# Where the conditioning products sit inside the first layer's attention

## The chip, the cores and the metric

One core of one Trainium2 chip runs the whole program. The metric is the device time of one execution in microseconds (us), lower is better; the figure compared is the median of the runs.

## The reference, cut to what matters

A two-layer backbone works on 256 latent tokens and 256 context tokens of width 1024. Each layer computes six conditioning vectors (shift, scale and gate for the token mixers, shift, scale and gate for the experts) from a conditioning vector `c` for the latents and `c_ctx` for the context:

```python
silu_c, silu_cc = silu(c), silu(c_ctx)
for l in range(2):
    need_ctx = l < 1
    mod  = silu_c  @ w_mod[l] + b_mod[l]      # 1024 -> 6 * 1024
    modc = silu_cc @ w_mod[l] + b_mod[l]
    sh_a, sc_a, gt_a, sh_f, sc_f, gt_f = split(mod, 6)
    h, hc = modln(x, g_attn[l], sh_a, sc_a), modln(xc, ...)
    y, yc = token_mixers(h, hc, ...)          # conv, neighbourhood attention, window attention
    x = x + gt_a * y
    h2 = modln(x, g_ffn[l], sh_f, sc_f)
    ...                                       # experts; the context only in layer 0
return rmsnorm(x, g_final)
```

Both attentions have six heads. A latent query reads 256 latent and 256 context keys in one softmax, a context query the 256 context keys alone. In layer 1 the context has no queries, since nothing reads its result.

## The kernel before, in words

**Order of a layer.** TensorE (PE) runs, in program order: the input projection, the attention, the merge (gates and branch projections), the output projection, the router and then the experts. All weights come through a ring of six 1 MB slots in SBUF, in the order of one list, `weight_stream`; SyncE issues the load of entry j once entry j - 6 has been read (`released`, `load`).

**Conditioning products.** One of the six vectors of a layer is a product with a 1024 x 1024 piece of `w_mod`, cut in four chunks of one ring slot each. `mod(l, sec, j2)` on PE multiplies one chunk: eight matmuls at L891, which the trace counts as 16. The four chunks of a section add up in PSUM bank 7, and `mod_add` on VectorE (DVE) then adds the bias (L1732) and, for section 4, a second instruction with the norm's weights (L1736). GpSimd (POOL) sends the rows out and back broadcast (`rows_out`, `rows_in`), to be used in the output projection and later. Three sections, 2, 4 and 3 in this order, which is twelve chunks, are computed inside the attention of either layer.

**The attention** is a pipeline of steps, one head each (`STEPS`). Layer 0 has 24: twelve heads with latent queries (called latent steps), then twelve with context queries (context steps). Layer 1 has the twelve latent steps alone. For step s:

- PE computes the scores against the latent keys (`scores`, part 0, latent steps only) and the context keys (part 1) at L1032, for two steps at a time.
- DVE adds bias or mask while it evicts the latent part (L1925), ScalarE (ACT) copies the context part (L1532), DVE takes the row maximum (L1956, `negmax`), ACT the exponential (L1514), DVE divides (L1947, L1949).
- PE transposes the probabilities (`turn_p`, L1047); DVE (L1941) and ACT (L1523) evict them; PE multiplies with the values for two steps at a time (`attend`, L1062); ACT evicts (L1540).

The order on PE is written out by hand. One turn of its loop, numbered s, holds for odd s: part 0 of the scores of s + 1, `attend` of s - 3, `turn_p` of s - 1, part 1 of the scores of s + 1; for even s only `turn_p` of s - 1; and either ends with the chunks of `mod_chunks(l, s - 1)`. DVE's loop has `mod_add` of a section whose fourth chunk was in step s - 2 right behind the bias or mask of step s and ahead of the eviction L1941 of step s - 2. `mod` waits, at the first chunk of a section, for the `mod_add` of the section before, because both use bank 7.

`mod_chunks` before the change spreads the twelve chunks evenly over a layer's steps. In layer 0 that is one in every second step (steps 1, 3, ... 23), so six chunks are in latent steps and six in context steps. In layer 1 it is one in each of the twelve latent steps.

**Behind the attention** DVE and ACT split the first units of the next weight (L1855, L1487), then comes `mod_add` of the last section, then the last evictions and the last `attend`. PE's merge (L951) waits for the eviction L1540 of that `attend`.

Of the kernel before, what the change touches and what calls it, by code (L numbers as in the profile page):

```python
# [242 lines left out]
def steps(l):  # L243

    heads = [("na", h) for h in range(H_NA)] + [("win", g * 3 + h) for h in range(H_Q // H_KV) for g in range(H_KV)]
    return [(family, h, on_ctx) for on_ctx in ((False, True) if l < DEPTH - 1 else (False,)) for family, h in heads]


STEPS = [steps(l) for l in range(DEPTH)]
# [25 lines left out]
def program(nc, t, out):  # L275
    ctx = ExitStack()
    with ctx:
# [271 lines left out]
        def mod_chunks(l, s):  # L549

            n = 4 * len(MOD_IN[l])
            return range(n * s // len(STEPS[l]), n * (s + 1) // len(STEPS[l]))

        E0 = [0, NPAIR]
        Q0 = [0, NQUAD]
# [322 lines left out]
        def _(pe):  # L878
# [187 lines left out]
            def attention(l):  # L1066
                n = len(STEPS[l])
                for s in range(-1, n + 2):
                    if s == 1:

                        pe.wait_ge(rope_done, 4 * (l + 1))
                    if s % 2:
                        if s + 2 < n:
                            scores(l, s + 1, 0)
                        if 0 <= s - 3 < n:
                            attend(l, s - 3)
                    if 0 <= s - 1 < n:
                        turn_p(l, s - 1)
                    if s % 2 and s + 2 < n:
                        scores(l, s + 1, 1)  # L1080
                    if 0 <= s - 1 < n:
                        for i in mod_chunks(l, s - 1):
                            mod(*MOD_IN[l][i // 4], i % 4)
                pe.wait_ge(s_act, STEP0[l] + n)
                pe.wait_ge(s_dve, lat_steps(l, n - 1))
# [626 lines left out]
        def _(dve):  # L1712
# [189 lines left out]
            def attention(l):  # L1902
# [3 lines left out]
                for s in range(n + 2):  # L1906
# [24 lines left out]
                    if s >= 2:  # L1931
                        for i in mod_chunks(l, s - 2):
                            if i % 4 == 3:
                                mod_add(*MOD_IN[l][i // 4])
# [435 lines left out]
```

## Time and profile before

| | us |
|---|---|
| median of 3 runs | 1416.64 |
| lowest and highest run | 1409.31, 1421.74 |
| the profiled execution, its own time | 1422.49 |
| its span in the trace | 1420.8 |
| mean granted TensorE clock in it | 0.947 |
| PE busy | 1217.5 (86%) |
| DVE busy | 649.0 (46%) |
| ACT busy | 437.3 (31%) |

The span is the time from the first to the last instruction of the profiled execution; 1.7 us of its own time lie outside the span. Starts in the rows below count from the start of the span. A granted clock of 1.00 is full speed (2.4 GHz), 0.50 the lower level (1.2 GHz).

### The profile page before, as it was taken

To read this page: it belongs to the slowest core of one execution; us is meant where nothing else is said; L and a number is where in the kernel's file an instruction comes from. 1 tells how busy PE (TensorE), PEld (TensorE's weight loads), DVE (VectorE), ACT (ScalarE), POOL (GpSimd) and SP (SyncE) were. 2 spreads that over 40 slices of the span, in tenths; PEclk is the share of its full clock that TensorE was granted. 3 is DMA by queue.
4 is the path that set the end of the run, shared out by engine and by line. 5 is a ranking of instruction groups with operands and counts; after the bars stand their busy time and mean duration, and the time that the engine had idled before them with its cause. 6 is when DMAs were issued, how large, how long until landed. Compare 5 with 4: busy or idle time off the path is not lost.

```text
span 1420.8 us, 22239 instructions
## 1 busy us (share of the span) xinstructions
PE 1217.5 (86%) x8870; PEld 917.9 (65%) x8870; DVE 649.0 (46%) x1461; ACT 437.3 (31%) x1025; POOL 138.0 (10%) x175
## 2 busy tenths in 40 slices
PE   4999887999998878999998379988998688788972
PEld 2788754888888756556666269956998565444640
DVE  1545686354445493222221285576777543222223
ACT  2533466433343430001000274266665300000001
POOL 1510000111103400000000201000111100000001
PEclk9899999999999989999999679999999799999996
DMA  9952245322315778999999674247555569999894
GB/s 349 322 155 77 88 150 179 119 89 90 108 44 205 249 260 350 375 414 417 421 373 393 229 221 154 91 159 245 181 184 201 219 271 421 422 415 423 365 423 174
DMA packets 129503, 356.03 MB, mean 251 GB/s; under 512 B 20520, under 2 KB 82208, under 8 KB 105344
## 3 DMA queue, kind: packets, MB, share of 16 engines
q1 hardware_dynamic: 117136, 317.68, 60.1%
q0 software_dynamic: 6528, 18.59, 4.2%
q10 hardware_dynamic: 5744, 18.43, 3.3%
q8 instruction: 66, 1.08, 0.3%
q14 instruction: 29, 0.24, 0.0%
HBM read 332.62 MB, written 22.06 MB: 250 GB/s over the span
## 4 chain that ended last, share of the span: by engine, by line
PE 70%; DMA 13%; DVE 8%; issue 4%; ACT 2%; another core or an unknown queue 1%; SPq 0%; POOL 0%; DVEq 0%; POOLq 0%; ACTq 0%
PE banks L951 32%; PE banks L1180 13%; DMA ring<-in_w_e_up 8%; PE banks L1194 6%; PE banks L1172 4%; PE banks L1119 4%; PE banks L1047 2%; PE banks L891 2%; DMA ring<-in_w_mod 2%; PE banks L1062 2%; DMA ring<-in_w_e_down 2%; PE banks L1032 1%; PE banks L1144 1%; DVE att L1941 1%
## 5 line engine op out<-in xcount | busy, mean ns | idle before, releaser
L1855 DVE TENSOR_TENSOR w_lo_r<-ring,w_hi_r 128x256 fp32r<-128x256 f32 x480 | 222.9, 474 | 239.6 <-ACT w_hi_r L1487 238.4
L1487 ACT ACTIVATE w_hi_r<-ring 128x256 fp32r<-128x256 f32 x480 | 197.4, 416 | 303.0 <-PE banks L951 253.7
L1180 PE MATMUL banks<-ring,arena 128*64 128x256 f32 x2032 | 236.9, 387 | 38.3 <-DMA ring<-in_w_e_up 12.9
L951 PE MATMUL banks<-h_hi,w_hi_r 128*128 128x512 f32 (+1 forms) x640 | 221.9, 347 | 6.6 <-DVE h_lo L1786 5.3
L1180 PEld LDWEIGHTS banks<-ring,arena 128*64 128x64 f32 x2032 | 155.3, 139 | 110.5 <-issue 24.0
L951 PE MATMUL banks<-h_lo,w_hi_r 128*128 128x512 f32 (+1 forms) x640 | 220.3, 344 | 0.0
L951 PE MATMUL banks<-h_hi,w_lo_r 128*128 128x512 f32 (+1 forms) x640 | 220.0, 344 | 0.0
L1194 PE MATMUL banks<-ring,att 128*64 128x512 f32 x480 | 117.7, 634 | 25.3 <-issue 23.0
L951 PEld LDWEIGHTS banks<-h_hi,w_hi_r 128*128 128x128 f32 x640 | 122.7, 192 | 23.3 <-ACT arena L1458 4.7
L951 PEld LDWEIGHTS banks<-h_hi,w_lo_r 128*128 128x128 f32 x640 | 122.7, 192 | 14.2
L951 PEld LDWEIGHTS banks<-h_lo,w_hi_r 128*128 128x128 f32 x640 | 122.8, 192 | 13.8
L1609 ACT ACTIVATE arena<-banks 128x256 f32<-128x256 f32 x32 | 12.3, 384 | 324.4 <-PE banks L1180 324.4
L2189 DVE TENSOR_TENSOR arena<-arena,banks 128x256 f32<-128x256 f32 x32 | 13.5, 421 | 201.3 <-PE banks L1180 201.3
L951 PE MATMUL banks<-w_hi_r,h_hi 128*128 128x256 f32 x320 | 92.8, 290 | 10.6 <-DVE w_lo_r L1855 10.3
L1194 PEld LDWEIGHTS banks<-ring,att 128*64 128x64 f32 x480 | 39.2, 144 | 86.1 <-issue 84.9
L951 PE MATMUL banks<-w_hi_r,h_lo 128*128 128x256 f32 x320 | 91.3, 285 | 0.0
L951 PE MATMUL banks<-w_lo_r,h_hi 128*128 128x256 f32 x320 | 91.2, 285 | 0.0
L1172 PE MATMUL banks<-att_r,h_hi 128*128 128x256 f32 x336 | 85.5, 293 | 0.0
L1172 PE MATMUL banks<-att_r,h_lo 128*128 128x256 f32 x336 | 81.3, 281 | 0.0
L1172 PEld LDWEIGHTS banks<-att_r,h_hi 128*128 128x128 f32 x336 | 63.4, 189 | 16.7 <-issue 16.7
L951 PEld LDWEIGHTS banks<-w_hi_r,h_hi 128*128 128x128 f32 x320 | 62.0, 194 | 13.5 <-DVE w_lo_r L1855 12.2
L891 PE MATMUL banks<-ring,cond 128*32 128x256 f32 x768 | 53.9, 415 | 18.7 <-DMA ring<-in_w_mod 18.3
(236 smaller groups left out, 1592.2 us busy)
## 6 DMA issues: line engine op xcount, KB each, us to landing
ring<-in_w_e_gate SPq DMA_DIRECT2D x64, 1024.0 KB, 9.5
ring<-in_w_e_up SPq DMA_DIRECT2D x63, 1024.0 KB, 9.7
ring<-in_w_e_down SPq DMA_DIRECT2D x60, 1024.0 KB, 10.1
ring<-in_w_mod SPq DMA_DIRECT2D x48, 1024.0 KB, 5.8
ring<-in_w_in SPq DMA_DIRECT2D x38, 1024.0 KB, 6.0
expert_rows<-arena ACTq DMA_DIRECT2D x32, 512.0 KB, 8.4
ring<-in_w_o SPq DMA_DIRECT2D x8, 1024.0 KB, 5.3
ring<-in_w_branch SPq DMA_DIRECT2D x8, 640.0 KB, 4.7
```

Of the source, the lines that this page charges most:

```text
L891: ins = mm(banks[32 * q:32 * q + 32, mod_bank(l, sec), 0:CW], cond32[:, 2 * j2 + k, :], w[:, k, q * CW:(q + 1) * CW], start=j2 == 0 and k ...
L951: ins = mm(out_ap, a, b, start=k == 0 and p_ == 0, stop=k == KD - 1 and p_ == 2)
L1032: ins = mm(banks[:, 2 * e + part, b * SEQ:(b + 1) * SEQ], arena[p0:p0 + HD, tn, q0 + b * P:q0 + (b + 1) * P], arena[p0:p0 + HD, kt, part * ...
L1047: ins = turn(banks[:, 4 + b, q * P:(q + 1) * P], S[s % 3][:, b, q * P:(q + 1) * P], ident)
L1062: ins = mm(banks[HD * e:HD * e + HD, O_BANK, 0:2 * P], vals[:, t0 + q, v0:v0 + HD], PT[e][:, q, :], start=q == 0, stop=q == n - 1)
L1119: ins = mm(outs[half], wt, y, start=k == BRANCH[b][0] and p_ == 0, stop=k == BRANCH[b][-1] and p_ == 2)
L1144: ins = mm(banks[0:NR, 0, 0:n], w_router[:, k, :], hT[k][:, 0:n], start=k == 0, stop=k == KD - 1)
L1172: ins = mm(out, h[:, tt, k * P:(k + 1) * P], picked[:, tt, :], start=tt == 0 and h is th_hi, stop=tt == QT[l] - 1 and h is th_lo)
L1180: ins = mm(banks[e * CAP:(e + 1) * CAP, bank, 0:DE], x[:, k, e * CAP:(e + 1) * CAP], w[:, k * DE:(k + 1) * DE], start=k == 0, stop=k == KD ...
L1194: ins = mm(banks[e * CAP:(e + 1) * CAP, Y_BANK + half, :], rows[:, k, e * CAP:(e + 1) * CAP], w[k][:, half * 512:half * 512 + 512], start= ...
L1487: fn(w_hi[:, u % AHEAD, :, :], chunk(key)[:, q * KU:(q + 1) * KU, :], ACT.Copy).then_inc(w_hi_ready, 1)
L1855: v.tensor_tensor(w_lo[:, u % AHEAD, :, :], chunk(key)[:, q * KU:(q + 1) * KU, :], w_hi[:, u % AHEAD, :, :].bitcast(F32), ALU.subtract).th ...
```

## The change

`mod_chunks` counts the latent steps of the layer and puts the chunks into these alone. In layer 0 twelve chunks meet twelve latent steps, one in each, and the context steps have none. Layer 1 has latent steps only, so nothing changes there. PE's and DVE's loops both call `mod_chunks`, so `mod_add` moves along: that of section 2 goes from DVE's turn 9 to turn 5, of section 4 from turn 17 to turn 9, of section 3 from turn 25, behind the last step, to turn 13, inside the context steps. The order of the weight stream stays.

```diff
         def mod_chunks(l, s):
 
             n = 4 * len(MOD_IN[l])
-            return range(n * s // len(STEPS[l]), n * (s + 1) // len(STEPS[l]))
+            latent = sum(not x[2] for x in STEPS[l])
+            return range(n * min(s, latent) // latent, n * min(s + 1, latent) // latent)
```

## Rows read from the trace of the kernel before

**Rows 1.** The page's chain of work that ended last, by engine.
```profile
PE 70%; DMA 13%; DVE 8%; issue 4%; ACT 2%; another core or an unknown queue 1%; SPq 0%; POOL 0%; DVEq 0%; POOLq 0%; ACTq 0%
```

**Rows 2.** Timeline of DVE, layer 0: row maxima of steps 2, 4, 6, 11.
```profile
170.78 1.22 DVE L1956 TENSOR_REDUCE negmax<-att 128x2 f32<-128x1024 f32 x1 [0.89 <-ACT att L1532]
...
178.87 1.22 DVE L1956 TENSOR_REDUCE negmax<-att 128x2 f32<-128x1024 f32 x1
...
186.93 1.22 DVE L1956 TENSOR_REDUCE negmax<-att 128x2 f32<-128x1026 f32 x1
...
206.90 1.22 DVE L1956 TENSOR_REDUCE negmax<-att 128x2 f32<-128x1026 f32 x1
```

**Rows 3.** Timeline of DVE, layer 1: row maxima of steps 2, 4, 6, 8, 10, 11.
```profile
935.15 1.22 DVE L1956 TENSOR_REDUCE negmax<-att 128x2 f32<-128x1024 f32 x1 [0.89 <-ACT att L1532]
...
944.18 1.22 DVE L1956 TENSOR_REDUCE negmax<-att 128x2 f32<-128x1024 f32 x1
...
952.39 1.22 DVE L1956 TENSOR_REDUCE negmax<-att 128x2 f32<-128x1026 f32 x1
...
960.45 1.22 DVE L1956 TENSOR_REDUCE negmax<-att 128x2 f32<-128x1026 f32 x1
...
969.18 1.22 DVE L1956 TENSOR_REDUCE negmax<-att 128x2 f32<-128x1026 f32 x1
...
972.99 1.22 DVE L1956 TENSOR_REDUCE negmax<-att 128x2 f32<-128x1026 f32 x1
```

**Rows 4.** Timeline of all engines, layer 0, one pair of context steps.
```profile
235.15 0.69 DVE L1956 TENSOR_REDUCE negmax<-att 128x2 f32<-128x514 f32 x1 [0.31 <-ACT att L1532]
...
235.48 1.07 PE L891 MATMUL banks<-ring,cond 128*32 128x256 f32 x16
...
236.87 0.36 ACT L1523 ACTIVATE att<-banks 128x256 f32<-128x256 f32 x1
...
237.33 1.08 PE L1062 MATMUL banks<-att,arena 128*64 128x256 f32 x8 [0.78 <-issue]
...
240.73 0.69 DVE L1956 TENSOR_REDUCE negmax<-att 128x2 f32<-128x514 f32 x1 [0.31 <-ACT att L1532]
```

**Rows 5.** Timeline, layer 0: the context pair that holds section 4's `mod_add`.
```profile
223.37 0.69 DVE L1956 TENSOR_REDUCE negmax<-att 128x2 f32<-128x512 f32 x1 [0.32 <-ACT att L1532]
...
224.90 0.42 DVE L1732 TENSOR_TENSOR modr<-banks,modr 128x256 f32<-128x256 f32 x1 [0.85 <-PE banks L891]
...
229.57 0.69 DVE L1956 TENSOR_REDUCE negmax<-att 128x2 f32<-128x514 f32 x1 [0.15 <-ACT att L1532]
```

**Rows 6.** Timeline of PE, layer 0: chunk behind step 11, then `attend`.
```profile
212.27 1.07 PE L891 MATMUL banks<-ring,cond 128*32 128x256 f32 x16
213.53 1.95 PE L1062 MATMUL banks<-att,arena 128*64 128x256 f32 x16 [0.19 <-issue]
```

**Rows 7.** Timeline, layer 0: the end of the attention.
```profile
246.03 1.43 DVE L1855 TENSOR_TENSOR w_lo_r<-ring,w_hi_r 128x256 fp32r<-128x256 f32 x4
...
247.78 0.42 DVE L1732 TENSOR_TENSOR modr<-banks,modr 128x256 f32<-128x256 f32 x1 [0.32 <-PE banks L891]
```

**Rows 8.** Timeline of PE, layer 0: the last `attend`.
```profile
248.59 1.08 PE L1062 MATMUL banks<-att,arena 128*64 128x256 f32 x8 [0.88 <-DVE att L1941]
```

**Rows 9.** Busy time by stretch; behind POOL: granted clock, DMA share, GB/s.
```profile
162.00:165.00 3.00, 0.80 (x8) 0.76 (x8) 1.88 (x3) 2.97 (x7) 0.00 (x0) 1.00 0.00 0
...
165.10:172.00 6.90, 6.15 (x31) 4.38 (x32) 5.66 (x12) 2.95 (x7) 0.00 (x0) 0.51 0.00 0
```

**Rows 10.** Busy time by stretch, same columns: context steps; a later stretch.
```profile
211.10:243.30 32.20, 25.30 (x236) 14.82 (x238) 21.59 (x64) 22.85 (x73) 1.16 (x2) 1.00 0.53 165
...
428.00:436.00 8.00, 3.93 (x29) 3.32 (x27) 6.30 (x8) 3.10 (x6) 5.97 (x7) 1.00 0.94 365
```

**Rows 11.** Timeline of PE: scores of two steps, step 2 and a context pair.
```profile
168.04 2.08 PE L1032 MATMUL banks<-arena 64*128 64x256 f32 x8
...
238.94 1.13 PE L1032 MATMUL banks<-arena 64*128 64x256 f32 x8
```

## Prediction

> **What bounds the kernel now.** I read the chain of work first: it is mostly on TensorE, with DMA second [rows 1]. That share is an average over stages and says little of a change that touches one stage, layer 0's attention, some 90 us of the span. So I went to the timeline of that stage and took the start of DVE's row maximum as the beat of the pipeline, one per step. In the latent steps a pair takes 8.06 us (186.93 - 178.87) [rows 2], with DVE busy nearly all of it. In the context steps a pair takes 5.58 us (240.73 - 235.15) [rows 4]. There the chunk of the conditioning product runs on PE at 235.48 for 1.07 us and is done at 236.55, but PE then idles 0.78 us until `attend` at 237.33. `attend` waits for ACT's eviction, which ends at 236.87 + 0.36 = 237.23. The chunk lies inside a wait of PE for ACT. A chain view may still list it, because it follows PE backwards in program order; the reader is to look at the idle time behind it.
>
> **The natural experiment.** Layer 1 already runs what layer 0 will run: twelve latent steps of the same shapes, one chunk in each, `mod_add` at the same turns 5 and 9. So the latent half needs no model: its price is the difference of two distances in one trace.
>
> **The change part by part.**
>
> 1. *Latent steps.* From step 2's row maximum to step 11's, layer 0 takes 206.90 - 170.78 = 36.12 us [rows 2] and layer 1 takes 972.99 - 935.15 = 37.84 us [rows 3]: **+1.72 us** for six more chunks and one more `mod_add`. It is not spread evenly. The undisturbed pair of layer 1 (952.39 to 960.45) takes 8.06 us, the same as in layer 0, so a second chunk per pair costs nothing once the pipeline runs: DVE covers it. Two places pay. Steps 2 to 4 take 9.03 us against 8.09, +0.94: the chunk behind step 0 runs at the lower clock, ahead of a transpose. The pair with section 4's two instructions on DVE takes 969.18 - 960.45 = 8.73 against 8.06, +0.67. The pair with section 2's takes 8.21, +0.15; the rest, 0.04, is what layer 0's own section 2 costs now, with its sign turned, and rounding. Queued behind PE's added chunks are the transposes of the odd turns; behind `mod_add` on DVE is the eviction L1941, for which `attend` waits.
>
> 2. *Section 4 leaves the context steps.* The pair that holds its `mod_add` takes 229.57 - 223.37 = 6.20 us [rows 5], against 5.58 undisturbed: **-0.62 us**.
>
> 3. *The six chunks leave the context steps.* They run where PE waits for ACT, see above: **0**. If that cover were missing, each would be worth 1.07 us; that is a rival.
>
> 4. *Section 3 comes into turn 13 of DVE.* Its chunk sits behind step 11 and ends at 212.27 + 1.07 = 213.34, ahead of an `attend` that starts at 213.53 [rows 6]. A chunk is at this place now too, but no `mod_add` waits for it. Afterwards DVE must wait for it, then run 0.42 us, then evict, and `attend` comes behind: chunk end 213.34, some 0.14 until DVE starts (224.90 less the end of its chunk shows the same), 0.42 for the addition, and the eviction of 0.69 us, so `attend` at about 214.6 against 213.53. That is **+1.1 us**. Bounds: +0.15, what section 2's addition costs in layer 1, where DVE is busy anyway; and +1.3, if the chunk of step 10, which is new, delays the transposes ahead of it by a fifth of a us. I take 1.1, since this is a place where DVE idles and waits, unlike layer 1's.
>
> 5. *The end of the attention.* DVE's split ends at 247.46, and then it waits until 247.78 for the last chunk, adds for 0.42 us, evicts and releases the last `attend` at 248.59 [rows 7, 8]. Without chunk and addition the eviction starts at 247.46 instead of about 248.12: **-0.66 us**. Next in line is then the split itself. The merge starts earlier by the same amount.
>
> 6. *Loads, rows, waits.* The ring's loads follow the chunks, so layer 0 asks for 1 MB per latent step instead of one in two; layer 1 does that now without a lost beat. The first gate weights are then loaded earlier than they are needed. POOL's `rows_out` of all three sections moves earlier, and nobody waits for them inside the attention. The wait of a section's first chunk for the addition of the one before comes closer, but layer 1 shows it free at the same distance. All at **0**, covered by the beat of DVE; without the cover a late chunk would show as a wait on the ring.
>
> 7. *TensorE's clock in the context steps.* This is the part that the trace of before doesn't show. In the context steps PE is busy 25.30 of 32.20 us at a granted clock of 1.00 [rows 10]. Six chunks less are 6.4 us less, so it will be busy for about 59% of the time, with a gap of about 1.8 us in every pair (the 0.78 us and the 1.07 us in front of it joined). From below, the price is nothing: a stretch in which PE was busy 3.93 of 8.00 us kept 1.00 [rows 10]. It can't be a gain, as the clock is already full. From above: after a stretch with 0.80 us of work in 3.00 the clock fell, and it stayed at the lower of its two levels, 1.2 GHz, for 6.9 us [rows 9]. At that level a group of scores takes 2.08 us against 1.13 [rows 11]. In a context pair `attend`, transpose and scores follow each other on the path for some 2.8 us; by the same ratio (1.84) they would take 5.2, so a pair at the lower level costs +2.4 us, and all six +14.4. The gap of 1.8 us, with a short transpose and another short gap ahead of it, is nearer to the stretch that fell than to the context steps as they are. I take one fall, one pair: **+2.4 us**.
>
> The Trainium skill, "TensorE: Matmul & The Clock Gate", section "Part 1: The HAM clock gate", holds that the lower clock is the default and only activity lifts it. By this rule the chunks, idle filler as they look here, are what holds the clock up in the context steps, and taking them out is not free; by the row of 428 to 436 alone it would be. This rule is what the last rival builds on.
>
> **Sum**: 1.72 - 0.62 + 1.1 - 0.66 + 2.4 = +3.9 us, on the profiled execution's 1422.49 us: 1426.4. That execution lies 5.9 us above the median of the runs shown, so I carry the difference over to the median: 1416.64 + 3.9 = **1420.6 us**. A measurement of this kernel can tell about 1% (14 us) from no change; all of the terms together are a third of that.
>
> **The rivals.**
>
> - *The clock holds.* Then the sum is +1.5 us, 1418.2 us. For it speaks that the stretch before is at 1.00 throughout and the one at 428 too; against it the length of the new gap. Chance 0.25.
> - *The chunks in the context steps are on the path after all.* Then each of the six gives back up to 1.07 us, -6.4 us, and the sum without a fall of the clock is -4.9 us: 1411.7 us. For it: the chain view walks through them. Against: the idle time behind each of them, and ACT's eviction that ends right ahead of `attend` [rows 4]. Chance 0.07.
> - *The clock stays down through the context steps* (slower by over 1%). The place is step 12 to 23, the price 2.4 us for each of six pairs, 14.4 us, plus 1.5: 1416.64 + 15.9 = 1432.5 us. It decides from the point where the 1.8 us gap alone brings the clock down in every pair and the work at the lower level doesn't lift it again. Against it: after the fall at 165.1 the clock was back after 6.9 us of work, and at the lower level a pair keeps PE busy for longer. Chance 0.10.
> - *The change doesn't do what it says.* With n = latent = 12 the ranges are one chunk for steps 0 to 11 and empty above, and both loops call the same function. In layer 1 they are as before. Chance under 0.02, and then no change.
>
> **How the numbers follow.** The forecast, with one or two short falls of the clock, has a chance of 0.56; its own range is 1417 to 1424. The whole range must also hold the spread of the runs, which reach from 7.3 us below to 5.1 us above the median. Low end: the sum without a fall less that spread, 1418.2 - 7.3 = 1411. High end: 1420.6 + 5.1 = 1426, drawn out to 1430 for three to four pairs at the lower clock. Faster by over 1% would need more than 14 us, which no case gives: 0.03 for what I don't see. Slower by over 1% is the rival of the clock: 0.09. Within 1%: 0.88.
>
> **What would show each step.** The latent pair at about 8.06 us with two chunks, and 37.8 us from step 2 to step 11; section 4's addition in the latents at about +0.7; `attend` behind step 11 about 1.1 us later relative to the row maximum of step 12; context pairs at 5.58 us with an idle time of PE of about 1.8 us ahead of `attend` instead of 0.78; the last addition gone from the end; and a granted clock under 1.00 in one or two context pairs, with scores of about 2.1 us there. I am wrong if context pairs get shorter than 5.58 us, if a chunk waits for the ring, or if the clock stays low beyond two pairs. A gate or expert stage that changes its length by itself would be outside of all this.

## The result and the profile after

| | before | changed |
|---|---|---|
| median of 22 runs each | 1419.02 us | 1426.42 us |
| lowest, highest | 1409.31, 1428.45 | 1420.15, 1433.90 |
| the profiled execution: span, mean granted clock | 1420.8 us, 0.947 | 1428.7 us, 0.943 |

The ratio is 1.0057, with a 95% interval of 1.0042 to 1.0072: about 8.1 us slower (the two medians lie 7.4 us apart), where I had forecast 3.9. The instructions are the same in number; the line numbers of the changed kernel are one higher. The chain by engine hardly moved against [rows 1]:

```profile
PE 72%; DMA 13%; DVE 8%; issue 4%; ACT 2%; another core or an unknown queue 1%; SPq 0%; POOL 0%; DVEq 0%; POOLq 0%; ACTq 0%
```

**Where the time went.** I cut layer 0's attention at the row maxima (the distance of two starts in DVE's timeline) and at the first matmul of the merge:

| us from one start to the next | before | changed | difference |
|---|---|---|---|
| step 2 to step 11 | 36.12 | 37.64 | +1.52 |
| step 11 to step 14 | 10.89 | 12.08 | +1.19 |
| step 14 to step 22 | 22.94 | 26.76 | +3.82 |
| step 22 to the merge | 9.58 | 10.05 | +0.47 |
| the merge's start to its first branch matmul | 32.75 | 34.24 | +1.49 |

The first two rows are the moved work, nearly as forecast. The last three are another thing. Busy time by stretch, columns as in [rows 9, 10]: the changed kernel's latent steps and its steps 14 to 22, then the same steps 14 to 22 in the kernel before.

```profile
170.09:207.73 37.64, 35.95 (x360) 21.81 (x354) 32.92 (x72) 23.97 (x58) 3.88 (x6) 0.99 0.80 269
219.81:246.57 26.76, 17.78 (x97) 10.43 (x95) 14.80 (x45) 16.64 (x53) 0.00 (x0) 0.81 0.02 4
```
```profile
217.79:240.73 22.94, 17.40 (x161) 9.81 (x159) 15.82 (x48) 16.31 (x53) 1.16 (x2) 1.00 0.55 175
```

The granted clock over steps 14 to 22 is 0.81, where it was 1.00 before. DMA is at 0.02 there, against 0.55 before, so the loss is not a transfer that came to disturb these steps. DVE's timeline of the changed kernel, the row maxima of steps 14, 16, 18, 20 and 22:

```profile
219.81 0.69 DVE L1957 TENSOR_REDUCE negmax<-att 128x2 f32<-128x512 f32 x1 [0.48 <-ACT att L1533]
...
226.97 0.69 DVE L1957 TENSOR_REDUCE negmax<-att 128x2 f32<-128x512 f32 x1 [0.87 <-ACT att L1533]
...
234.04 0.69 DVE L1957 TENSOR_REDUCE negmax<-att 128x2 f32<-128x514 f32 x1 [0.64 <-ACT att L1533]
...
241.00 0.69 DVE L1957 TENSOR_REDUCE negmax<-att 128x2 f32<-128x514 f32 x1 [0.51 <-ACT att L1533]
...
246.57 0.69 DVE L1957 TENSOR_REDUCE negmax<-att 128x2 f32<-128x514 f32 x1 [0.31 <-ACT att L1533]
```

Three pairs of four take 7.16, 7.07 and 6.96 us, the last one 5.57 like those before [rows 4]. PE's timeline tells why: `attend`, transposes and scores in the first long pair, `attend` in the second, and `attend` in the short one.

```profile
221.99 1.82 PE L1063 MATMUL banks<-att,arena 128*64 128x256 f32 x8 [1.95 <-ACT att L1524]
223.74 1.12 PE L1048 MATMUL banks<-consts,att 128*128 128x128 f32 x4
224.79 1.52 PE L1033 MATMUL banks<-arena 64*128 64x256 f32 x8
226.24 0.66 PE L1048 MATMUL banks<-consts,att 128*128 128x128 f32 x4
229.15 1.97 PE L1063 MATMUL banks<-att,arena 128*64 128x256 f32 x8 [2.25 <-ACT att L1524]
...
243.18 1.09 PE L1063 MATMUL banks<-att,arena 128*64 128x256 f32 x8 [1.98 <-ACT att L1524]
```

PE idles about 2 us ahead of each `attend` instead of 0.78 [rows 4], and after most of these gaps the same eight records of `attend` take 1.8 to 2.0 us instead of 1.1. The idle time was predicted; that the clock would be down in most of the pairs was not.

**Turn 13.** The chunk behind step 11, section 3's addition, and `attend`, which answer to [rows 6]:

```profile
213.27 1.07 PE L892 MATMUL banks<-ring,cond 128*32 128x256 f32 x16
...
214.48 0.42 DVE L1733 TENSOR_TENSOR modr<-banks,modr 128x256 f32<-128x256 f32 x1 [1.82 <-PE banks L892]
...
215.55 1.95 PE L1063 MATMUL banks<-att,arena 128*64 128x256 f32 x16 [1.21 <-DVE att L1942]
```

DVE waits 1.82 us for the chunk, adds, and `attend` comes 1.21 us after PE is free, where it came after 0.19.

**The end of the attention**, which answers to [rows 7, 8]: the split, the last `attend`, and two matmuls of the merge.

```profile
252.20 1.43 DVE L1856 TENSOR_TENSOR w_lo_r<-ring,w_hi_r 128x256 fp32r<-128x256 f32 x4
...
254.01 1.97 PE L1063 MATMUL banks<-att,arena 128*64 128x256 f32 x8 [0.56 <-DVE att L1942]
...
256.62 0.77 PE L952 MATMUL banks<-h_hi,w_hi_r 128*128 128x512 f32 x1 [0.64 <-issue]
...
261.14 0.40 PE L952 MATMUL banks<-h_lo,w_hi_r 128*128 128x512 f32 x1
```

The addition is gone from here, but the last `attend` takes 1.97 us against 1.08 [rows 8], and the merge begins with matmuls at the lower clock. Busy time by stretch:

```profile
252.00:255.00 3.00, 2.10 (x10) 1.32 (x12) 1.96 (x7) 1.39 (x5) 0.00 (x0) 0.50 0.00 0
255.00:258.00 3.00, 2.36 (x9) 1.32 (x6) 0.00 (x0) 1.87 (x3) 1.41 (x3) 0.50 0.01 3
...
261.00:264.00 3.00, 3.00 (x15) 2.47 (x14) 0.85 (x2) 0.98 (x3) 0.29 (x1) 1.00 0.00 0
```

### The profile page after: what moved, and what is told of

Its sections match the earlier page's. It is cut to its first block, busy times and chain, and to the rows that moved or that the text cites. A ratio compares the mean times of both kernels' runs of the same rounds, so it can differ in the third digit from the quotient of the medians.

```text
span 1428.7 us, 22239 instructions
## 1 busy us (share of the span) xinstructions
PE 1224.4 (86%) x8870; PEld 923.0 (65%) x8870; DVE 648.6 (45%) x1461; ACT 437.8 (31%) x1025; POOL 138.7 (10%) x175
## 3 DMA queue, kind: packets, MB, share of 16 engines
q8 instruction: 66, 1.08, 0.3%
## 4 chain that ended last, share of the span: by engine, by line
PE 72%; DMA 13%; DVE 8%; issue 4%; ACT 2%; another core or an unknown queue 1%; SPq 0%; POOL 0%; DVEq 0%; POOLq 0%; ACTq 0%
PE banks L952 32%; PE banks L1181 14%; DMA ring<-in_w_e_up 8%; PE banks L1195 5%; PE banks L1120 4%; PE banks L1173 4%; PE banks L1063 2%; PE banks L892 2%; PE banks L1048 2%; PE banks L1033 2%; DMA ring<-in_w_mod 1%; DMA ring<-in_w_e_gate 1%; DMA ring<-in_w_in 1%; DMA ring<-in_w_e_down 1%; PE banks L1145 1%
## 5 line engine op out<-in xcount | busy, mean ns | idle before, releaser
L1195 PE MATMUL banks<-ring,att 128*64 128x512 f32 x480 | 114.6, 620 | 23.3 <-issue 20.9
```

Of the source, the lines that this page charges most:

```text
L1195: ins = mm(banks[e * CAP:(e + 1) * CAP, Y_BANK + half, :], rows[:, k, e * CAP:(e + 1) * CAP], w[k][:, half * 512:half * 512 + 512], start= ...
```

## The experiments

**The theory** after the result: the chunks in the context steps cost nothing and did a second job, they kept TensorE busy enough to hold its clock. Taking them out costs 7 of the 8 us, moving them in costs the rest. **The rival**: the twelve chunks crowded into the latent steps, with their loads and additions, cost the time, and the low clock goes along with it.

Beside the profile each run lists its span and mean granted clock. From these I work out the time at the lower level, span x (1 - clock) / 0.5, and its mean over the runs of a kernel.

**Filler where the chunks were (e1).** The changed kernel with idle matmuls of a chunk's form; `consts` is moved through, nobody reads the result.

```diff
+            def filler(count):
+                for q in range(count):
+                    mm(banks[32 * (q % 4):32 * (q % 4) + 32, MOD_BANK, 0:CW], cond32[:, 0, :], C["cos"],
+                       start=True, stop=True)
...
                         for i in mod_chunks(l, s - 1):
                             mod(*MOD_IN[l][i // 4], i % 4)
+                        if STEPS[l][s - 1][2] and s - 1 > 12 and s % 2 == 0:
+                            pe.wait_ge(mod_out, MOD_AT[(0, 3)] + 1)
+                            filler(8)
```

> The changed kernel with idle filler on TensorE: behind the context steps 13, 15, ... 23, where the kernel before had its chunks, eight matmuls of a chunk's form whose result nobody reads. Theory (the clock): the filler holds the granted clock at 1.00 through the context steps, a context pair takes 5.6 us again, and the time falls to the kernel before plus 1.4 us (+0.1%), some 6 us under the changed kernel. Rival (the moved chunks, or DMA traffic that moved with them, cost the time elsewhere): the filler changes nothing, +0.5 to +0.6% over the kernel before.

Measured: 1414.68 us against 1418.12, ratio 0.9978 (0.9954 to 1.0003). The changed kernel stands at 1.0057, so work that computes nothing takes off some 11 us. Steps 14 to 22, and in one pair the filler (L1070) and the `attend` behind it:

```profile
217.45:239.75 22.30, 17.39 (x161) 9.89 (x159) 15.07 (x45) 16.30 (x53) 0.00 (x0) 1.00 0.02 6
```
```profile
228.92 1.07 PE L1070 MATMUL banks<-consts,cond 128*32 128x256 f32 x16
230.78 1.08 PE L1063 MATMUL banks<-att,arena 128*64 128x256 f32 x8 [0.79 <-issue]
```

The clock is 1.00 and a pair takes 5.58 us; the filler itself lies in PE's idle time and costs nothing on the path. The rival falls: all chunks are still in the latent steps. But the time came out under the kernel before, where I had expected 1.4 us over it; that is taken up again below.

**Half the filler (e2).** `filler(4)` in the same places.

> As the run with eight filler matmuls, but four in each place, 0.5 us of work instead of 1.07. Theory (the clock): half the filler shortens the idle time of TensorE enough, the clock stays at 1.00 or falls at most once; kernel before +0.1 to +0.2%. If the clock falls as often as without filler: +0.5%. Rival (moved work): +0.5 to +0.6%.

Measured: 1421.75 us, ratio 1.0022 (1.0000 to 1.0044). Steps 14 to 22:

```profile
218.06:243.53 25.47, 19.17 (x135) 10.87 (x136) 14.88 (x46) 16.53 (x53) 0.00 (x0) 0.87 0.02 5
```

Two pairs of four are long (229.20 to 236.37 and 236.37 to 243.53), two take 5.57. The cost falls as the work in the gap grows: none gives 1.0057, half 1.0022, full 0.9978. I had expected at most one fall with half the filler; there are two.

**The kernel before, its context chunks narrowed (e3).** Nothing is added to the latent steps. The six chunks in the context steps move 2 columns instead of 256; the other columns of sections 3 and 4 are left out.

```diff
+        NARROW = [(0, 4, 2), (0, 4, 3), (0, 3, 0), (0, 3, 1), (0, 3, 2), (0, 3, 3)]
...
+                cols = 2 if (l, sec, j2) in NARROW else CW
                 for k in (0, 1):
                     for q in range(4):
-                        ins = mm(banks[32 * q:32 * q + 32, mod_bank(l, sec), 0:CW], cond32[:, 2 * j2 + k, :],
-                                 w[:, k, q * CW:(q + 1) * CW], start=j2 == 0 and k == 0, stop=j2 == 3 and k == 1)
+                        ins = mm(banks[32 * q:32 * q + 32, mod_bank(l, sec), 0:cols], cond32[:, 2 * j2 + k, :],
+                                 w[:, k, q * CW:q * CW + cols], start=j2 == 0 and k == 0, stop=j2 == 3 and k == 1)
```

> The kernel before, its chunks where they are, but those of the context steps (six of the twelve) move 2 columns instead of 256. All instructions, waits, loads and additions stay; the other columns of sections 3 and 4 are left out. Nothing is added to the latent steps. Theory (the clock): TensorE idles in the context steps, the clock falls there in several pairs, and the time rises by 4 to 7 us (+0.3 to +0.5%). Rival (the moved chunks cost it): no rise, or a small gain, 0 to -0.1%.

Measured: 1496.33 us, ratio 1.0549. This time is of no use: other values in sections 3 and 4 send tokens to other experts, and from the first expert matmul to the last of layer 0 it takes 327.2 us instead of 254.4. The trace has 64 expert matmuls there, 824.0 to 864.9 us, in a spill stage for tokens over an expert's capacity, that the kernel before doesn't run. The design was at fault: the router reads these sections. Its attention comes ahead of the router and can be read. Steps 14 to 22, and a narrowed chunk with the groups behind it (line numbers three to four higher than before):

```profile
217.15:244.20 27.05, 19.36 (x173) 11.87 (x174) 15.51 (x48) 16.65 (x53) 1.16 (x2) 0.81 0.50 157
```
```profile
223.05 0.31 PE L894 MATMUL banks<-ring,cond 128*32 128x2 f32 x16
...
227.18 2.04 PE L1035 MATMUL banks<-arena 64*128 64x256 f32 x8
...
232.06 1.63 PE L1065 MATMUL banks<-att,arena 128*64 128x256 f32 x8 [2.02 <-ACT att L1526]
```

27.05 us against 22.94 before and 26.76 changed, at the same clock of 0.81. The latent steps are as before (36.10 us from step 2 to step 11). Instructions, waits, loads and additions are all in place; only the columns are missing, and with them 0.76 us of work per chunk (0.31 us against 1.07). The loss of the context steps comes from the work that is gone, not from anything that moved. Nor does it go with DMA traffic: the share is 0.50 here at a clock of 0.81, and 0.02 in e1 at 1.00.

**Section 3's addition late (e4).** The changed kernel, with that addition behind everything else of turn 13.

```diff
                     if s >= 2:
                         for i in mod_chunks(l, s - 2):
-                            if i % 4 == 3:
+                            if i % 4 == 3 and not (l == 0 and i == 11):
                                 mod_add(*MOD_IN[l][i // 4])
...
+                    if s >= 2:
+                        for i in mod_chunks(l, s - 2):
+                            if i % 4 == 3 and (l == 0 and i == 11):
+                                mod_add(*MOD_IN[l][i // 4])
```

> The changed kernel with the addition of section 3 (DVE's turn 13) moved behind everything else of that turn, so that the eviction and attend don't wait for it. My step 4 priced its place at 1.1 us: the distance of the row maxima of steps 11 and 14 falls from 12.1 to about 11 us. The clock still falls in the context steps, so the time is 1.1 us under the changed kernel, which is within what a run scatters: kernel before +0.4 to +0.5%. If DVE's wait hides behind something else, the distance stays 12.1.

Measured: 1424.43 us, ratio 1.0042 (1.0023 to 1.0060). From step 11 to step 14 it takes 10.89 us instead of 12.08, exactly what the kernel before takes. DVE's timeline, turn 13:

```profile
212.31 0.69 DVE L1942 COPY att<-banks 128x512 f32<-128x512 f32 x1 [0.77 <-PE banks L1048]
...
214.27 0.41 DVE L1733 TENSOR_TENSOR modr<-banks,modr 128x256 f32<-128x256 f32 x1
```

The eviction no longer waits for the chunk, and the addition starts without a wait: all of the 1.19 us was order on DVE. Steps 14 to 22 take 28.50 us here, at a clock of 0.76, so the gain of this edit can't be read from the whole time.

**The kernel before with late additions (e5)**: the same edit with the condition `l == 0 or i == 11` on the kernel before.

> The kernel before with the additions of layer 0's sections, and of layer 1's last one, moved behind everything else of their turn on DVE. Theory (an addition ahead of the eviction costs what the pairs show): 0.6 us back in the pair of section 4, 0.7 us behind layer 0's last step, about 1.2 behind layer 1's; together 2.5 us under the kernel before (-0.2%). The clock isn't touched: low-clock time as before. Rival: DVE's additions hide, and the pairs keep 6.20 us.

Measured: 1417.04 us, ratio 0.9984 (0.9963 to 1.0004). Steps 14 to 22, then section 4's two instructions on DVE:

```profile
215.96:238.27 22.31, 17.40 (x161) 9.91 (x159) 15.74 (x47) 16.29 (x53) 1.13 (x2) 1.00 0.57 180
```
```profile
224.74 0.41 DVE L1732 TENSOR_TENSOR modr<-banks,modr 128x256 f32<-128x256 f32 x1
225.18 0.43 DVE L1736 SCALAR_TENSOR_TENSOR modr<-modr,g_rows 128x256 f32<-128x256 f32 x1
```

22.31 us against 22.94: 0.63 back, and step 22 to the merge takes 8.84 against 9.58, 0.74 back; behind layer 1's last step 8.91 against 10.12. So steps 2 and 5 of the prediction were priced rightly. In e1, the changed kernel with its clock held, step 22 to the merge takes 8.84 us too. The three gains add up to 2.6 us in the trace; the ratio gives 2.3, and isn't told from no change.

**Filler at the start of both attentions (e6)**: `filler(16)` on the kernel before, in PE's turn 1, where it waits for the first bias.

> The kernel before with 16 filler matmuls (2.1 us) in either layer where TensorE waits for the first bias at the start of the attention. Theory (the price of step 1's cold start is the clock): the fall at the start of the attention is gone, the row maxima of steps 0 to 4 take 16.3 us or less instead of 16.7 in layer 0 and 17.6 in layer 1, and low-clock time falls by about 13 us; 2 us under the kernel before (-0.15%). Rival (the cold start is DVE's and ACT's, not the clock's): same distances, no change.

Measured: 1416.50 us, ratio 0.9992 (0.9970 to 1.0014). The filler (L1069), the scores behind it, the first transposes and the scores of step 2:

```profile
159.86 1.93 PE L1069 MATMUL banks<-consts,cond 128*32 128x256 f32 x32
162.65 1.14 PE L1032 MATMUL banks<-arena 64*128 64x256 f32 x8 [0.85 <-DVE att L1932]
164.59 1.09 PE L1047 MATMUL banks<-consts,att 128*128 128x128 f32 x8 [0.81 <-DVE att L1956]
165.61 1.13 PE L1032 MATMUL banks<-arena 64*128 64x256 f32 x8
```

The scores that took 2.08 us [rows 11] take 1.13. From step 0 to step 2 it takes 7.62 and 7.63 us in the two layers instead of 8.61, and layer 1's steps 2 to 11 take 36.84 instead of 37.84: 1.00 of the 1.72 us that I had called the price of six more chunks was the low clock at the start. Mean time at the lower level: 130.0 us against 138.0, less of a fall than the 13 expected, and the time is not told from no change.

**Both together (e7)** and the changed kernel with everything (e8): filler in the context steps, filler at the starts, section 3 and layer 1's last section late.

> Both edits to the kernel before together: late additions and the filler at the start. If they add up: 4 to 5 us under the kernel before (-0.3%). No chunk moves.

> The changed kernel with everything that it costs taken out but section 4's addition: filler behind the context steps, filler at the start of both attentions, section 3 and layer 1's last section added late. Theory: with the clock held and the wait of turn 13 gone, all twelve chunks in latent steps cost no more than 0.7 us in layer 0, so the time is that of the kernel before with late additions and filler plus 0.7 us, -0.2 to -0.3% against the kernel before. If moving the chunks has a cost of another kind, it stays above the kernel before.

Measured: e7 1415.14 us, ratio 0.9986 (0.9960 to 1.0013); e8 1417.85 us, ratio 0.9997 (0.9976 to 1.0017). From the row maximum of step 0 to the merge e7 takes 85.73 us and e8 86.56. With the clock held and no wait in turn 13, all that remains of the change in layer 0 is 0.83 us. In the whole time both came out short of what I had expected, -0.3% and -0.2 to -0.3%, and neither is told from no change.

**Second looks (e9 to e12)**: e1 and e7 again, the changed kernel and the one before again.

> The run with eight filler matmuls a second time, since its time (ratio 0.9978) came out under what its own trace explains: the attention of layer 0 is 0.4 us shorter there than before, and 1.0 us of that is an early recovery of the clock at its start. If the first figure was scatter, the ratio is now 0.999 to 1.002; if the kernel really has a gain beyond the attention, 0.998 again.

> The changed kernel, one more profile. The clock falls again in the context steps, in two to four pairs of six, not in the same ones: from the row maximum of step 14 to that of step 22 it takes 24.7 to 29 us, against 22.3 at full clock. If the falls of the first profile were chance, it takes 22.3.

> The kernel before, one more profile: no fall of the clock between the row maxima of steps 4 and 22 of layer 0, and 22.9 us from step 14 to step 22, as in the first.

> The kernel before with late additions and filler at the start, a second time. By its trace it is 2.4 us shorter in layer 0's attention and 3.2 us shorter in layer 1's; if that arrives in the time, the ratio is 0.996, if later stages scatter it away, 0.998 to 1.000 again.

Measured: e9 1416.40 us, ratio 0.9979 (0.9961 to 0.9997); e12 1416.38 us, ratio 0.9981 (0.9962 to 1.0001). Against the first profile of the kernel before, e7's trace is 5.6 us shorter in the two attentions; against e11, its second profile, 2.7 us, since there the clock was not down at the starts (7.70 and 7.64 us from step 0 to step 2). The ratios of e7 and e12 give 2.0 and 2.7 us. The two single profiles, e10 and then e11, steps 14 to 22:

```profile
218.04:245.91 27.87, 19.76 (x99) 12.10 (x96) 14.71 (x46) 16.47 (x53) 0.00 (x0) 0.76 0.01 4
```
```profile
215.75:238.68 22.93, 17.40 (x161) 9.82 (x159) 15.82 (x47) 16.29 (x53) 1.16 (x2) 1.00 0.55 176
```

The changed kernel's clock falls again, now in all four pairs, and is at the lower level at the start of the merge again; the kernel before holds 1.00. In the first pair of e10 the fall comes at another place than in the first profile:

```profile
220.22 1.08 PE L1063 MATMUL banks<-att,arena 128*64 128x256 f32 x8 [1.95 <-ACT att L1524]
...
222.18 2.08 PE L1033 MATMUL banks<-arena 64*128 64x256 f32 x8
```

Here `attend` still has the full clock and the scores behind it take 2.08 us. By the table's rows, e10 against e11 gives +0.79 us from step 2 to 11, +1.18 to step 14, +4.94 to step 22, +0.60 to the merge and +1.31 in its first part. Only the first differs much from the first pair of profiles: without the low clock at the start the latent steps cost 0.79 us more, not 1.52. In e11 alone, layer 1's steps 2 to 11 take 0.75 us longer than layer 0's, not 1.72.

The time at the lower level, over all runs:

| kernel | runs | mean clock | us at the lower level | ratio |
|---|---|---|---|---|
| before (beside e1) | 29 | 0.9516 | 137.3 | 1 |
| changed | 22 | 0.9436 | 160.7 | 1.0057 |
| e4, addition late | 12 | 0.9446 | 157.7 | 1.0042 |
| e2, half filler | 12 | 0.9473 | 149.7 | 1.0022 |
| e1, full filler | 12 | 0.9512 | 138.1 | 0.9978 |
| e9, the same again | 12 | 0.9526 | 134.2 | 0.9979 |

Layer 0, from step 0 to the first branch matmul, has by the clocks of its stretches about 28 us at the lower level in the first profile of the changed kernel and 27 in e10, against 7 and 3 in the two of the kernel before. So the falls are no chance of one execution.

**What stays open.** e1 and e9, the same kernel twice, are 3 us faster than the kernel before, and of the two intervals the second just lies below 1; yet from step 0 to the merge they take 87.7 and 88.9 us, the kernel before 88.1 and 87.2. Nothing in the attention explains the gain. The rest of the span varies by 12 us between the two profiles of the same kernel before, so profiles of single executions can't place it. So of the 11 us between the changed kernel and this one, the attention and the merge of layer 0 show 7.7 to 8.9; the rest has no known reason, and may be scatter.

## Why the prediction was right or wrong

The forecast (+3.9 us, within 1%) has the right sign, the change stays within 1%, and 1426.42 lies in the whole range of 1411 to 1430. It does not lie in the forecast's own range of 1417 to 1424: it is in the whole range because the high end had been drawn out to three or four pairs at the lower clock. Of the 5.8 us between 1420.6 and 1426.42, 2.4 are the kernel before itself, whose median over 22 runs is 1419.02 and not 1416.64. The size of the change was short by half, by one step.

- *Step 1, latent steps, +1.72*: measured +1.52 in the first profile, with an undisturbed pair at 8.05 us as forecast, but +0.79 in the second. The chunks and section 4's addition cost 0.7 to 0.8 us (e6, e8, e10); the rest is the low clock at the start, which comes and goes between executions. That 1.72 met 1.52 so closely is luck: both profiles happened to have it.
- *Steps 2 and 5, -0.62 and -0.66*: measured -0.63 and -0.74 (e5). Both right, the second 0.08 us short.
- *Step 3, the chunks cost nothing on the path*: right. Without them a pair at full clock takes 5.57 us.
- *Step 4, +1.1*: measured +1.19, and gone with the order (e4). Right.
- *Step 6, loads and waits*: DMA worked at a share of 0.80 in the latent steps and no chunk in the attention waited for it. Right.
- *Step 7, "I take one fall, one pair: +2.4 us"*: this failed. The count was wrong: three pairs of four from step 14 to 22 in one profile, all four in the other. The price of one was about 1.5 us, not 2.4, since the lower level never covered the whole work of a pair: it was mainly `attend` in one profile, mainly the scores in the other. And I ended the sum at the merge, where the last fall goes on: 1.2 us on the last steps (10.05 against the 8.84 that they take at full clock) and 1.5 on the merge's start. Together 4.5 + 1.2 + 1.5 = 7.2 us in the place of 2.4. (Its busy share of 59% was also reckoned with six chunks gone from a stretch that loses five: the chunk behind step 11, at 212.27, stays. With five it is 62%.)

I had seen the gap of 1.8 us in every pair and compared it with two single stretches. The same gap comes back every 5.6 us, so if it can bring the clock down once, it can in every pair; nothing in the rows spoke for one pair alone. The rival of a clock that stays down had the place right, but not the form: in a long pair of the first profile the clock is back by the last transposes (0.66 us at 226.24, against 1.12 at 223.74) and down again behind the next gap (`attend` at 229.15). The single gap of 1.98 us at 243.18 was followed by `attend` at full clock, so the length of a gap alone doesn't tell which pairs fall; what does is open.

The Trainium skill, "TensorE: Matmul & The Clock Gate", section "A second HAM failure mode: psum-queue depth-cycling", tells of another kernel, which cycles through PSUM banks, that short idle times between groups of matmuls, often enough, make the clock swing between its two levels. The traces here show such a swing with another cause of the gaps, PE's wait for ACT's eviction: gaps of about 2 us, PE busy 17.78 of 26.76 us, a mean clock of 0.81.

## What to carry to other kernels

Work off the critical path isn't always free to move: before you take work out of TensorE's gaps, read the idle time that is left and whether it repeats. Where a move can't be avoided, idle matmuls in the gap may help: here they cost nothing on the path and gave back all of the loss. An addition ahead of an eviction that others wait for costs its own wait too: section 3's, 0.42 us long, cost 1.19 us, and nothing once it stood last in the turn.

## What the runs showed of the hardware

- Gaps of about 2 us in every pair, with PE busy 17.78 of 26.76 us and 19.76 of 27.87, went with a mean granted clock of 0.81 and 0.76. In the kernel before, with gaps of 0.6 to 1.4 us ahead of `attend` and PE busy 17.40 of 22.94 us, it was 1.00.
- The number of instructions in the gap did not decide it: 16 records of 2 columns, 0.31 us (e3), went with 0.81; 16 of 256 columns, 1.07 us (e1), with 1.00 and no long pair; 8 of 256 columns, 0.64 us (e2), with 0.87 and two long pairs of four. Columns and busy time changed together here, so these runs don't tell which of them counts.
- Time at the lower level is not time lost: about 21 us more of it in layer 0's attention and merge (28 against 7) came with 7.2 us of loss, and about 24 more in e10 (27 against 3) with some 8.
